# The last columns of a final RMSNorm: which engine multiplies, and where the inverse rms is read

## Chip, cores and metric

One core of a Trainium2 chip runs the whole program. The metric is the time of one execution on the device in microseconds. The program is written engine by engine: TensorE, VectorE, ScalarE, GpSimd and SyncE (SP, which issues transfers) each have their own list of instructions and meet through semaphores.

## The reference

The function is one inference step of two decoder layers over 520 tokens (512 of a prompt, 8 of a decode batch) with 1024 features. Each layer has a mixer and a SwiGLU feed-forward block, each with an RMSNorm ahead of it and a residual sum behind it. What matters here is the end: the last residual sum and the final norm.

```python
def rms_norm(x, gain=None):
    x32 = x.astype(jnp.float32)
    y = x32 * lax.rsqrt(jnp.mean(x32 * x32, axis=-1, keepdims=True) + EPS)
    if gain is not None:
        y = y * gain.astype(jnp.float32)
    return y.astype(x.dtype)
...
        x = x + swiglu(rms_norm(x, norm_ffn[i]), w_ffn_gate[i], w_ffn_up[i], w_ffn_down[i])
    return rms_norm(x, norm_final), jnp.stack(new_gla), jnp.stack(new_pool), jnp.stack(new_ret)
```

## The kernel before

Activations lie transposed: tile `x` has 128 partitions by 8 feature tiles by 520 token columns, so feature 128 m + p of a token is row p of tile m. Products with fp32 weights are made of three matmuls each (high times high, high times low, low times high parts), and weights stream in through two buffers. The order on each engine is written out by hand.

The mean over features runs over partitions. It is taken by TensorE: squares, summed over the tiles, are multiplied by a column of 1/1024 (`y_sum`, L1878), which gives a column of mean squares for each block of 128 tokens. ScalarE takes the root, VectorE the reciprocal (`rr`), and TensorE spreads it over all partitions by transposing a broadcast column (`y_spread`, L1890) into PSUM. The five blocks begin at tokens 0, 128, 256, 384 and 392; the last two overlap.

The final norm is done in two parts, `Y_PARTS` (L72). Part 0 is columns 0 to 255, part 1 columns 256 to 519. TensorE computes the last feature tile (tile 7) of the last product in two halves (L1897 to L1911); part 0 goes on beside the second half, part 1 begins when that half is done. `s_rr`, `s_bc` and `s_rstd` count the steps of these norms: reciprocal written, spread done, spread copied.

In both parts the steps are the same. VectorE adds the residual for tile 7 and squares it (`last_squares`, L1261). TensorE adds up the mean squares, ScalarE takes the root (L736, L740), VectorE the reciprocal (L1273), TensorE spreads it. ScalarE copies the spread from PSUM to `rstd` in SBUF: L738 in part 0, L742 and L743 in part 1. On that copy wait two engines. VectorE multiplies six of the eight tiles, `Y_DVE`, by their gain and `rstd` in one instruction each (L1276). GpSimd multiplies tiles 5 and 6, `Y_POOL` (L1386); their gain has been applied by ScalarE beforehand (L734, semaphore `s_xg`). SP stores two tiles at a time, in the order of `Y_STORES`, each when both tiles are written (L349 to L353).

```python
Y_DVE, Y_POOL, Y_STORES = (0, 1, 2, 3, 4, 7), (5, 6), ((0, 1), (5, 6), (2, 3), (4, 7))
...
                for m in Y_DVE:
                    dve.scalar_tensor_tensor(out=x[:, m, a:b], in0=x[:, m, a:b], scalar=gain(4, m), in1=rstd[:, a:b],
                                             op0=ALU.mult, op1=ALU.mult).then_inc(s_y, 1)
```

At the end SP waits for all stores (L355 to L359). The block of engines then closes; the instructions that close it (a DRAIN of each engine and a barrier between them) stand in the profile at L186, the line that opens the context, and those that open the program at L1986.

Of the kernel before, what the change touches and what calls it, by code (L numbers as in the profile page):

```python
# [26 lines left out]
ACT = mybir.ActivationFunctionType  # L27
ALU = mybir.AluOpType
ds = bass.ds

P = 128
DM, KT = 1024, 8
NP_, NS, T = 512, 8, 520
HT = T // 2
BLK = NP_ // P
# [32 lines left out]

Y_DVE, Y_POOL, Y_STORES = (0, 1, 2, 3, 4, 7), (5, 6), ((0, 1), (5, 6), (2, 3), (4, 7))
Y_AFTER = (4, 9)  # L70

Y_PARTS = ((0, 2 * P, (0, 1)), (2 * P, T, (2, 3, 4)))  # L72

# [5 lines left out]
DEC_AT = 3 * P  # L79
# [4 lines left out]
def build(nc, io):  # L84
# [3 lines left out]
    def fixed(name, shape, dt):  # L88
# [9 lines left out]
    x = fixed("x", [P, KT, T], F32)  # L98
    h = [fixed("h_hi", [P, KT, T], F32R), fixed("h_lo", [P, KT, T], F32R)]
    rstd, acc, sq, rs, t0, t1, t2, t3 = [fixed(n, [P, T], F32)  # L100
                                         for n in ("rstd", "acc", "sq", "rs", "t0", "t1", "t2", "t3")]
# [26 lines left out]
    states, _ = region("states", [P, 2, NCH, P], F32, o)  # L128
    ex, o = region("ex", [P, 2, T], F32, o3)
    kdtok, _ = region("kdtok", [P, BLK, 256], F32, o3)  # L130
# [3 lines left out]
    gsil, _ = region("gsil", [P, 4, T], F32, o)  # L134
# [51 lines left out]
    with ExitStack() as ctx:  # L186
# [93 lines left out]
        def gain(n, m):  # L280
            return vec[:, ds(V_GAIN + 8 * n + m, 1)]
# [5 lines left out]
        def _(sp):  # L287
# [55 lines left out]
            phase(C_OO, N_OO, io["w_oo"], W_FULL, 4)  # L343
            phase(C_F[1], N_F, io["w_f1"], W_FULL)
            phase(C_D[1], N_D, io["w_d1"], W_DOWN)
            for part, (a, b, _) in enumerate(Y_PARTS):
                for m0, m1 in Y_STORES:
                    if m1 in Y_POOL:
                        sp.wait_ge(s_yp, len(Y_POOL) * part + Y_POOL.index(m1) + 1)  # L349
                    else:  # L350
                        sp.wait_ge(s_y, len(Y_DVE) * part + Y_DVE.index(m1) + 1)
                    pair = slice(m0, m1 + 1, m1 - m0)
                    sp.dma_start(io["y"][:, pair, a:b], x[:, pair, a:b]).then_inc(s_yst, 16)  # L353

            sp.wait_ge(s_yst, 16 * KT)  # L355
            sp.wait_ge(s_es, 16 * 3)
# [6 lines left out]
        def _(act):  # L363
# [374 lines left out]
            act.activation(rstd[:, 0:2 * P], ax[2][:, 0:2 * P], ACT.Copy).then_inc(s_rstd, 1)  # L738
            act.wait_ge(s_ms, 6)
            act.activation(rt[:, 2:5], ax[0][:, 66:69], ACT.Sqrt, bias=eps[:, 0:1]).then_inc(s_rt, 1)  # L740
            act.wait_ge(s_bc, 6)
            act.activation(rstd[:, 2 * P:NP_], ax[1][:, 2 * P:NP_], ACT.Copy)  # L742
            act.activation(rstd[:, NP_:T], ax[0][:, DEC_AT + P - NS:DEC_AT + P], ACT.Copy).then_inc(s_rstd, 1)  # L743


        @block.vector
        def _(dve):
# [522 lines left out]
            for part, (a, b, blocks) in enumerate(Y_PARTS):  # L1270
                last_squares(part, HT * part, HT * part + HT)
                dve.wait_ge(s_rt, 5 + part)
                dve.reciprocal(rr[:, blocks[0]:blocks[-1] + 1], rt[:, blocks[0]:blocks[-1] + 1]).then_inc(s_rr, 1)  # L1273
                dve.wait_ge(s_rstd, 5 + part)
                for m in Y_DVE:
                    dve.scalar_tensor_tensor(out=x[:, m, a:b], in0=x[:, m, a:b], scalar=gain(4, m), in1=rstd[:, a:b],  # L1276
                                             op0=ALU.mult, op1=ALU.mult).then_inc(s_y, 1)


        @block.gpsimd  # L1280
        def _(pool):
# [98 lines left out]
                for m in range(KT if n == 3 else KT - 1):  # L1380
                    squares(n, m, (s_out, m0 + m + 1))
            pool.wait_ge(s_xg, len(Y_POOL))
            for part, (a, b, _) in enumerate(Y_PARTS):
                pool.wait_ge(s_rstd, 5 + part)
                for m in Y_POOL:
                    pool.tensor_tensor(x[:, m, a:b], x[:, m, a:b], rstd[:, a:b], ALU.mult).then_inc(s_yp, 1)  # L1386


        @block.tensor
        def _(pe):  # L1390
# [498 lines left out]

            def y_spread(part):  # L1890
                pe.wait_ge(s_rr, 5 + part)
                for i in Y_PARTS[part][2]:
                    dst = ax[2 - part][:, P * i:P * i + P] if i < BLK else ax[0][:, DEC_AT:DEC_AT + P]
                    ins = pe.transpose(dst, rr[:, i:i + 1].to_broadcast([P, P]), ident[:])
                ins.then_inc(s_bc, 1)

# [103 lines left out]
```

## Time and profile before

| | us |
|---|---|
| median of 3 runs | 1449.97 (1449.5 to 1450.01) |
| the profiled execution | 1446.39 |
| its span, first to last instruction | 1444.8 |
| TensorE busy | 1424.0 (99%) |
| VectorE busy | 698.6 (48%) |
| ScalarE busy | 471.2 (33%) |
| GpSimd busy | 148.0 (10%) |
| the last product's last matmul starts | 1432.62 |
| the last store is issued | 1440.26 |

All times inside the program are microseconds from the start of its first instruction, in the one profiled execution. The profiled execution's own time is 1.6 us above its span and 3.6 us below the median of the runs. Busy time does not count instructions that only wait, branch or issue transfers, and a chain of waits is followed back from the last instruction that does work.

### The profile page before, as it was taken

The page shows a single profiled execution, that of the slowest core. Times are in us where ns is not written, and L with a number is a line of the kernel's source. Part 1 is how long each engine was busy: PE and PEld are TensorE (multiplying, and loading weights), DVE is VectorE, ACT ScalarE, POOL GpSimd, SP SyncE. Part 2 cuts the span into 40 slices and gives each one's busy share as a digit, 9 for nine tenths or more (in the row PEclk, how much of TensorE's full clock was granted, in tenths as well). Part 3 has the DMA queues.
Part 4 walks back from the last instruction along what each step waited for, and adds up shares of the span by engine and source line. Part 5 has one row for each costly group of instructions (what it writes and reads, how often), then busy time and mean ns, then how long its engine had stood idle before and what let it go on. Part 6 is the DMA issues. An engine that isn't in the chain of part 4 may idle for free.

```text
span 1444.8 us, 27646 instructions
## 1 busy us (share of the span) xinstructions
PE 1424.0 (99%) x11649; PEld 1398.5 (97%) x11649; DVE 698.6 (48%) x854; ACT 471.2 (33%) x546; POOL 148.0 (10%) x170
## 2 busy tenths in 40 slices
PE   6999999999999999999999999999999999999997
PEld 6999999999999999999989989989999999999997
DVE  5675544444443334474574764874344444442323
ACT  5433332222222213244363462572232222221111
POOL 0011310000000112012011020112300000000221
PEclk9999999999999999999999999999999999999998
DMA  7221222222222223556264272552322222222221
GB/s 253 84 107 52 88 88 88 87 94 105 91 69 80 84 96 108 213 177 204 80 231 156 103 252 87 191 188 90 114 88 88 87 87 87 87 89 81 80 100 60
DMA packets 32487, 165.95 MB, mean 115 GB/s; under 512 B 3921, under 2 KB 6353, under 8 KB 20785
## 3 DMA queue, kind: packets, MB, share of 16 engines
q1 hardware_dynamic: 22048, 127.02, 25.2%
q0 software_dynamic: 10384, 38.16, 7.5%
q8 instruction: 40, 0.66, 0.2%
q14 instruction: 15, 0.11, 0.0%
HBM read 140.58 MB, written 24.59 MB: 114 GB/s over the span
## 4 chain that ended last, share of the span: by engine, by line
PE 98%; DVE 0%; POOL 0%; DMA 0%; ACT 0%; issue 0%; DVEq 0%; SPq 0%; ACTq 0%
PE ps L1403 86%; PE ax L1776 2%; PE ax L1785 2%; PE ax L1758 1%; PE ps L1904 1%; PE ps L1500 1%; PE ax L1422 1%; PE ax L1797 1%; PE ax L1706 1%; PE ax L1743 0%; PE ax L1429 0%; PE ps L1477 0%; DMA x<-in_x 0%; PE ax L1577 0%; PE ax L1766 0%; POOL acc L1295 0%
## 5 line engine op out<-in xcount | busy, mean ns | idle before, releaser
L1403 PE MATMUL ps<-h_hi,whi 128*128 128x260 f32 x2400 | 486.9, 284 | 0.6 <-DVE eq L766 0.6
L1403 PE MATMUL ps<-h_hi,wlo 128*128 128x260 f32 x2400 | 483.5, 283 | 0.0
L1403 PE MATMUL ps<-h_lo,whi 128*128 128x260 f32 x2400 | 482.6, 283 | 0.0
L1403 PEld LDWEIGHTS ps<-h_hi,whi 128*128 128x128 f32 x2400 | 371.2, 189 | 6.0 <-DVE rv L766 2.5
L369 ACT ACTIVATE whi<-raw 128x2048 fp32r<-128x2048 f32 (+1 forms) x119 | 210.6, 1770 | 490.5 <-PE ps L1403 482.2
L1403 PEld LDWEIGHTS ps<-h_hi,wlo 128*128 128x128 f32 x2400 | 369.9, 188 | 0.0
L1403 PEld LDWEIGHTS ps<-h_lo,whi 128*128 128x128 f32 x2400 | 369.1, 188 | 0.0
L750 DVE TENSOR_TENSOR wlo<-raw,whi 128x2048 fp32r<-128x2048 f32 (+1 forms) x119 | 254.3, 2137 | 130.3 <-ACT whi L369 130.1
L766 DVE TENSOR_TENSOR t<-ps,rstd 128x520 f32<-128x520 f32 x108 | 75.4, 698 | 272.2 <-PE ps L1403 267.5
L1403 PE MATMUL ps<-hid_hi,whi 128*128 128x260 f32 x660 | 133.2, 283 | 0.0
L1403 PE MATMUL ps<-hid_hi,wlo 128*128 128x260 f32 x660 | 132.7, 282 | 0.0
L1403 PE MATMUL ps<-hid_lo,whi 128*128 128x260 f32 x660 | 132.6, 282 | 0.0
L1403 PEld LDWEIGHTS ps<-hid_lo,whi 128*128 128x128 f32 x660 | 101.9, 188 | 0.0
L1403 PEld LDWEIGHTS ps<-hid_hi,wlo 128*128 128x128 f32 x660 | 101.7, 188 | 0.0
L1403 PEld LDWEIGHTS ps<-hid_hi,whi 128*128 128x128 f32 x660 | 101.6, 188 | 0.0
L516 ACT ACTIVATE t<-t 128x520 f32<-128x520 f32 x44 | 28.2, 641 | 171.9 <-DVE t L766 171.8
L766 DVE TENSOR_TENSOR x<-ps,x 128x520 f32 (+1 forms) x31 | 21.7, 700 | 120.0 <-PE ps L1403 119.8
L378 ACT ACTIVATE h_hi<-x,vec 128x520 fp32r<-128x520 f32 (+1 forms) x32 | 22.7, 725 | 125.1 <-DVE x L766 125.1
L1290 POOL TENSOR_TENSOR acc<-x 128x520 f32<-128x520 f32 x4 | 4.2, 1054 | 576.3 <-DVE x L766 537.7
L1071 DVE SCALAR_TENSOR_TENSOR sring<-ax,ks,sring 128x512 f32<-128x512 f32 x64 | 45.0, 745 | 25.6 <-PE ax L1797 25.6
L1293 POOL TENSOR_TENSOR sq<-x 128x520 f32<-128x520 f32 x27 | 28.4, 1054 | 241.6 <-DVE x L766 241.6
L1295 POOL TENSOR_TENSOR acc<-acc,sq 128x520 f32<-128x520 f32 x27 | 52.3, 1937 | 2.1
(279 smaller groups left out, 1515.1 us busy)
## 6 DMA issues: line engine op xcount, KB each, us to landing
raw<-in_w_f SPq DMA_DIRECT2D x44, 1024.0 KB, 4.7
raw<-in_w_oi SPq DMA_DIRECT2D x24, 1024.0 KB, 4.8
raw<-in_w_d SPq DMA_DIRECT2D x32, 704.0 KB, 4.0
sring<-in_ret_in POOLq DMA_DIRECT2D x32, 512.0 KB, 5.1
out_ret_s<-sring POOLq DMA_DIRECT2D x32, 512.0 KB, 3.8
raw<-in_w_oo SPq DMA_DIRECT2D x8, 1024.0 KB, 4.8
raw<-in_w_e SPq DMA_DIRECT2D x7, 1024.0 KB, 4.9
raw<-in_w_eo SPq DMA_DIRECT2D x4, 1024.0 KB, 4.9
```

Source lines behind the costliest of these rows:

```text
L369: act.activation(whi[slot][:, 0:size], raw[slot][:, 0:size], ACT.Copy).then_inc(s_whi, 1)
L378: act.activation(flat(h[0], m), flat(x, m), ACT.Copy, scale=gain(n, m)).then_inc(s_hhi, 1)
L516: act.activation(t1[:], t0[:], ACT.Silu).then_inc(s_sg, 1)
L750: dve.tensor_tensor(wlo[slot][:, 0:size], raw[slot][:, 0:size], whi[slot][:, 0:size].bitcast(F32), ALU.subtract).then_inc(s_wlo, 1)
L766: dve.tensor_tensor(out, ps[par][:, :, 0:HT], two(rstd) if other is None else other, op).then_inc(s_out, 1)
L1071: a = dve.scalar_tensor_tensor(out=sring[:, b % 4, t, :], in0=ax[2][:], scalar=ks[:, t, b:b + 1], in1=sring[:, b % 4, t, :], op0=ALU.mult, ...
L1293: pool.tensor_tensor(sq[:], x[:, m, :], x[:, m, :], ALU.mult).then_inc(s_sq, 1)
L1295: pool.tensor_tensor(acc[:], acc[:], sq[:], ALU.add).then_inc(s_acc, 1)
L1403: ins = pe.matmul(dst[t], lhs(a, kw), rhs[b][:, kx, HT * t:HT * t + HT], start=(first and n == 0 and q == 0), stop=(last and n == len(ks_) ...
L1422: ins = pe.matmul(ax[3][:, col + i:col + i + 1], src[:, a:a + P], ones[:, 0:1], start=True, stop=True)
L1776: ins = pe.matmul(ax[q % 2][:, P * j:NP_], v[:, j, P * q:P * q + P], p_[:, PROB_AT[j]:PROB_AT[j + 1]], start=(j == 0 and n == 0), stop=(j ...
L1785: ins = pe.matmul(ax[q][:], k[:, j, P * q:P * q + P], v[:, j, :], start=(j == 0 and n == 0), stop=(j == BLK - 1 and n == 2))
```

## The change

In part 1 all eight tiles are multiplied by VectorE. It reads the spread inverse rms in PSUM, where TensorE writes it; ScalarE's copy of part 1 and GpSimd's multiplies of part 1 go. Tiles 5 and 6, whose gain ScalarE has applied, are multiplied last, by a plain product of two tensors, and are stored last. The three blocks of part 1 are spread into one bank, `ax[1]`, so that its columns 0 to 263 are the tokens 256 to 519; the block of tokens 392 to 519 is written ahead of the block of tokens 384 to 511, which overlaps it. Part 0 stays as it is.

```diff
+Y_LAST = (0, 1, 2, 3, 4, 7, 5, 6)
+Y_LAST_STORES = ((0, 1), (2, 3), (4, 7), (5, 6))
...
-            for part, (a, b, _) in enumerate(Y_PARTS):
-                for m0, m1 in Y_STORES:
-                    if m1 in Y_POOL:
-                        sp.wait_ge(s_yp, len(Y_POOL) * part + Y_POOL.index(m1) + 1)
-                    else:
-                        sp.wait_ge(s_y, len(Y_DVE) * part + Y_DVE.index(m1) + 1)
-                    pair = slice(m0, m1 + 1, m1 - m0)
-                    sp.dma_start(io["y"][:, pair, a:b], x[:, pair, a:b]).then_inc(s_yst, 16)
+            def store_pair(m0, m1, a, b):
+                pair = slice(m0, m1 + 1, m1 - m0)
+                sp.dma_start(io["y"][:, pair, a:b], x[:, pair, a:b]).then_inc(s_yst, 16)
+
+            for m0, m1 in Y_STORES:
+                if m1 in Y_POOL:
+                    sp.wait_ge(s_yp, Y_POOL.index(m1) + 1)
+                else:
+                    sp.wait_ge(s_y, Y_DVE.index(m1) + 1)
+                store_pair(m0, m1, *Y_PARTS[0][:2])
+            for m0, m1 in Y_LAST_STORES:
+                sp.wait_ge(s_y, len(Y_DVE) + Y_LAST.index(m1) + 1)
+                store_pair(m0, m1, *Y_PARTS[1][:2])
...
-            act.wait_ge(s_bc, 6)
-            act.activation(rstd[:, 2 * P:NP_], ax[1][:, 2 * P:NP_], ACT.Copy)
-            act.activation(rstd[:, NP_:T], ax[0][:, DEC_AT + P - NS:DEC_AT + P], ACT.Copy).then_inc(s_rstd, 1)
...
-                dve.wait_ge(s_rstd, 5 + part)
-                for m in Y_DVE:
-                    dve.scalar_tensor_tensor(out=x[:, m, a:b], in0=x[:, m, a:b], scalar=gain(4, m), in1=rstd[:, a:b],
-                                             op0=ALU.mult, op1=ALU.mult).then_inc(s_y, 1)
+                if part == 0:
+                    dve.wait_ge(s_rstd, 5)
+                    spread_rstd = rstd[:, a:b]
+                else:
+                    dve.wait_ge(s_bc, 6)
+                    dve.wait_ge(s_xg, len(Y_POOL))
+                    spread_rstd = ax[1][:, 0:b - a]
+                for m in (Y_DVE, Y_LAST)[part]:
+                    if m in Y_POOL:
+                        a_ = dve.tensor_tensor(x[:, m, a:b], x[:, m, a:b], spread_rstd, ALU.mult)
+                    else:
+                        a_ = dve.scalar_tensor_tensor(out=x[:, m, a:b], in0=x[:, m, a:b], scalar=gain(4, m),
+                                                      in1=spread_rstd, op0=ALU.mult, op1=ALU.mult)
+                    a_.then_inc(s_y, 1)
...
-            for part, (a, b, _) in enumerate(Y_PARTS):
-                pool.wait_ge(s_rstd, 5 + part)
-                for m in Y_POOL:
-                    pool.tensor_tensor(x[:, m, a:b], x[:, m, a:b], rstd[:, a:b], ALU.mult).then_inc(s_yp, 1)
+            a, b, _ = Y_PARTS[0]
+            pool.wait_ge(s_rstd, 5)
+            for m in Y_POOL:
+                pool.tensor_tensor(x[:, m, a:b], x[:, m, a:b], rstd[:, a:b], ALU.mult).then_inc(s_yp, 1)
...
-                for i in Y_PARTS[part][2]:
-                    dst = ax[2 - part][:, P * i:P * i + P] if i < BLK else ax[0][:, DEC_AT:DEC_AT + P]
+                for i in ((0, 1), (2, 4, 3))[part]:
+                    dst = ax[2][:, P * i:P * i + P] if part == 0 else ax[1][:, BLOCKS[i] - 2 * P:BLOCKS[i] - P]
```

The last instructions of VectorE before, from the residual sum of part 1 on (`x_55` is `x`, `vec_68` holds the gains, `rstd_58` the copied spread; in brackets the semaphores that it waits for):

```order
L1264 TENSOR_TENSOR x_55<-ps0,x_55 128x260 [waits mtile_done]
L1268 TENSOR_TENSOR sq_60<-x_55 128x260 [waits squares_summed,last_x]
L1273 RECIPROCAL rr_71<-rt_70 128x3 [waits rms]
L1276 SCALAR_TENSOR_TENSOR x_55<-x_55,vec_68,rstd_58 128x264 [waits rstd_written]
L1276 SCALAR_TENSOR_TENSOR x_55<-x_55,vec_68,rstd_58 128x264 x5
```

The same place in the changed kernel, where `ax1` is the PSUM bank of the spread:

```order
L1269 TENSOR_TENSOR x_55<-ps0,x_55 128x260 [waits mtile_done]
L1273 TENSOR_TENSOR sq_60<-x_55 128x260 [waits squares_summed,last_x]
L1278 RECIPROCAL rr_71<-rt_70 128x3 [waits rms]
L1290 SCALAR_TENSOR_TENSOR x_55<-x_55,vec_68,ax1 128x264 [waits x_gained,rstd_spread]
L1290 SCALAR_TENSOR_TENSOR x_55<-x_55,vec_68,ax1 128x264 x5
L1288 TENSOR_TENSOR x_55<-x_55,ax1 128x264 x2
```

The multiplies now wait for TensorE's spread and no longer for ScalarE's copy, and two plain products stand behind the six.

The stores of SP before, four of part 0 and four of part 1, and the wait that closes its list:

```order
L353 DMA out_y<-x_55 128x2x256 [waits y_written]
L353 DMA out_y<-x_55 128x2x256 [waits y_written_by_gpsimd]
L353 DMA out_y<-x_55 128x2x256 [waits y_written] x2
L353 DMA out_y<-x_55 128x2x264 [waits y_written]
L353 DMA out_y<-x_55 128x2x264 [waits y_written_by_gpsimd]
L353 DMA out_y<-x_55 128x2x264 [waits y_written] x2
```

The same in the changed kernel:

```order
L351 DMA out_y<-x_55 128x2x256 [waits y_written]
L351 DMA out_y<-x_55 128x2x256 [waits y_written_by_gpsimd]
L351 DMA out_y<-x_55 128x2x256 [waits y_written] x2
L351 DMA out_y<-x_55 128x2x264 [waits y_written] x4
L189 UNCONDITIONAL_BRANCH [waits ret_dec_stored1,ret_dec_stored0,ret_dec_stored2,ret_state_stored,ret_dec_stored3,even_stores,y_stored]
```

All four stores of part 1 now follow VectorE's multiplies, the pair of GpSimd's former tiles last; the closing wait is the one of before.

## Rows read from the trace of the kernel before

**Rows 1.** The page: busy us and share by engine; the chain's shares.

```profile
PE 1424.0 (99%) x11649; PEld 1398.5 (97%) x11649; DVE 698.6 (48%) x854; ACT 471.2 (33%) x546; POOL 148.0 (10%) x170
...
PE 98%; DVE 0%; POOL 0%; DMA 0%; ACT 0%; issue 0%; DVEq 0%; SPq 0%; ACTq 0%
```

**Rows 2.** The chain in order of time, 1430 to 1446: start, us, what.

```profile
...
1435.29 0.86 PE ax L1894 x3
...
1436.17 0.38 ACT rstd L742
...
1438.62 1.62 DVE x L1276 x4
```

**Rows 3.** Instructions of closing line L186: ns min/median/max, first and last start.

```profile
L186 POOLq EVENT_SEMAPHORE  x2: 17/17/17, 1444.6 to 1444.7; - x2
...
L186 POOLq DRAIN  x1: 7877/7877/7877, 1436.7 to 1436.7; - x1
...
L186 SPq DRAIN  x1: 7/7/7, 1443.4 to 1443.4; - x1
```

**Rows 4.** Timeline of GpSimd, 1436.7 to 1438.3: start, us, what.

```profile
1436.70 0.74 POOL L1386 TENSOR_TENSOR x<-x,rstd 128x264 f32<-128x264 f32 x1 [5.70 <-ACT rstd L743]
1437.40 0.93 POOL L1386 TENSOR_TENSOR x<-x,rstd 128x264 f32<-128x264 f32 x1
```

**Rows 5.** The same view for opening line L1986: the DRAIN of GpSimd.

```profile
L1986 POOLq DRAIN  x1: 187/187/187, 0.6 to 0.6; - x1
```

**Rows 6.** Timeline of SP's queue: first and last of the final four stores.

```profile
1438.65 0.37 SPq L353 DMA_DIRECT2D out_y<-x  x1
...
1440.26 0.37 SPq L353 DMA_DIRECT2D out_y<-x  x1
```

**Rows 7.** DMA issues of these two stores: KB each, us from issue to landing.

```profile
out_y<-x SPq DMA_DIRECT2D x1, 264.0 KB, 2.2
...
out_y<-x SPq DMA_DIRECT2D x1, 264.0 KB, 3.0
```

**Rows 8.** Windows: us, busy (PE, PEld, DVE, ACT, POOL), clock, DMA share, GB/s.

```profile
1435.40:1435.60 0.20, 0.20 (x2) 0.20 (x3) 0.00 (x0) 0.00 (x0) 0.00 (x0) 0.50 0.07 20
1440.00:1440.50 0.50, 0.00 (x0) 0.00 (x0) 0.23 (x1) 0.00 (x0) 0.00 (x0) 0.50 1.06 355
1442.00:1442.50 0.50, 0.00 (x0) 0.00 (x0) 0.00 (x0) 0.00 (x0) 0.00 (x0) 0.50 0.98 359
```

**Rows 9.** Timeline of ScalarE: second gained tile, and the copy out of PSUM.

```profile
1420.47 0.73 ACT L734 ACTIVATE x<-x,vec 128x520 f32<-128x520 f32 x1 [0.99 <-POOL acc L1295]
...
1436.17 0.38 ACT L742 ACTIVATE rstd<-ax 128x256 f32<-128x256 f32 x1 [1.15 <-PE ax L1894]
```

**Rows 10.** Timeline of VectorE, 1436 to 1440: multiplies 1, 2, 3 and 6.

```profile
1436.66 1.07 DVE L1276 SCALAR_TENSOR_TENSOR x<-x,vec,rstd 128x264 f32<-128x264 f32 x1 [1.43 <-ACT rstd L743]
1437.65 0.96 DVE L1276 SCALAR_TENSOR_TENSOR x<-x,vec,rstd 128x264 f32<-128x264 f32 x1
1438.54 0.48 DVE L1276 SCALAR_TENSOR_TENSOR x<-x,vec,rstd 128x264 f32<-128x264 f32 x1
...
1439.75 0.48 DVE L1276 SCALAR_TENSOR_TENSOR x<-x,vec,rstd 128x264 f32<-128x264 f32 x1
```

**Rows 11.** VectorE's lines L958, L1079, L1268: ns min/median/max, starts, form.

```profile
L958 DVE SCALAR_TENSOR_TENSOR ev<-ev,vec,ax x4: 740/740/747, 137.1 to 144.7; 128x512 f32<-128x512 f32 x4
...
L1079 DVE SCALAR_TENSOR_TENSOR sq<-sring,qs,sq x8: 739/746/753, 636.7 to 946.0; 128x512 f32<-128x512 f32 x8
...
L1268 DVE TENSOR_TENSOR sq<-x x2: 428/428/428, 1424.4 to 1433.4; 128x260 f32<-128x260 f32 x2
```

**Rows 12.** Line L353 in the earlier part: issue ns, starts, us to landing.

```profile
L353 SPq DMA_DIRECT2D out_y<-x x4: 394/439/939, 1430.4 to 1432.7; - x4
...
DMA to landing us min/median/max: 2.8/3.3/3.5
```

**Rows 13.** Timeline of GpSimd, 1425 to 1432: its multiplies in the earlier part.

```profile
1429.15 1.85 POOL L1386 TENSOR_TENSOR x<-x,rstd 128x256 f32<-128x256 f32 x2 [8.72 <-ACT rstd L738]
```

## Prediction

> **What bounds the kernel now.** I read the page first, then the chain of waits in order of time, then the last 16 us engine by engine, and at the end the instructions of the line that closes the program. The page shows TensorE busy for 99% of the span and a chain that is 98% TensorE [rows 1]: nearly the whole kernel is a stream of matmuls, which this edit leaves alone. Only what lies behind the last product can move. The chain of waits shows that stretch [rows 2]: after the transposes of TensorE, which end at 1435.29 + 0.86 = 1436.15, comes ScalarE's copy, and then VectorE's multiplies to 1438.62 + 1.62 = 1440.24. There the chain stops, 4.6 us before the end of the span at 1444.8. A chain that stops early does not say what the end waited for, so I looked at the closing line.
>
> There every engine passes a DRAIN and meets the others at a barrier, of which GpSimd's two semaphore instructions, from 1444.6, are the last step before the release [rows 3]. SP is there early: its DRAIN takes 7 ns at 1443.4. GpSimd's DRAIN runs from 1436.7 for 7.88 us, to about 1444.55. Its last multiply ended at 1437.40 + 0.93 = 1438.33 [rows 4], so 6.2 us of the DRAIN lie behind all its work; the DRAIN at the start of the program took 187 ns in all [rows 5]. So I read **two arms** that run to the barrier:
>
> - the arm of SP: last store issued at 1440.26 [rows 6], landed 3.0 us later at 1443.26 [rows 7], SP's DRAIN at 1443.4;
> - the arm of GpSimd: last multiply 1438.33, plus 6.2 us, 1444.55.
>
> The second is later by some 1.1 us and sets the end. The profile's chain shows neither.
>
> A third thing is to be seen in the stores. The first of the four landed after 2.2 us, the last after 3.0 [rows 7]. From 1440.0 to 1442.5 the DMA engines were full (shares of 1.06 and 0.98) at about 355 GB/s [rows 8]. One store of 264 KB (270,336 bytes) takes 0.76 us at that rate, but the four were issued within 1.61 us [rows 6], so the last stood behind the others for 0.8 us.
>
> **The change part by part.** *The copies of ScalarE go.* L742 started at 1436.17 [rows 9], L743 followed it, and behind that VectorE started at 1436.66 [rows 10]. ScalarE started 0.02 us behind the transposes' end; VectorE now waits for the same event, with a second wait (the scaled tiles 5 and 6, ready since 1420.47 + 0.73 = 1421.2 [rows 9]) on the same instruction. I take 1436.2 for its start: 0.46 us earlier. The three transposes only change place and order in PSUM, so they cost what they did.
>
> *VectorE gets two tiles more and loses its neighbour.* Its first two multiplies took 1.07 and 0.96 us, the later ones 0.48, with starts 0.40 apart (1438.54 to 1439.75 in three steps) [rows 10]. The slow two are those that overlap GpSimd's multiplies, 1436.70 to 1438.33 [rows 4]. With GpSimd out of this part, I take 0.40 for each of the eight. The bounds are that 0.40 below and 1.0 (the distance of the first two starts) above; the lower is nearest, since nothing else runs beside the multiplies.
>
> *They read PSUM.* The same form, 128x512 with its second tensor in PSUM, took 740 to 747 ns at L958; with all tensors in SBUF it took 739 to 753 ns at L1079 [rows 11]. So I add nothing. The Trainium skill says otherwise (VectorE: DVE Perf Modes, "The TRN2 errata"): its table has 120 cycles of fixed cost for a PSUM source against 58 for SBUF. At its 0.96 GHz that is 0.065 us for each multiply, by my estimate 0.5 us for eight, and the sum below would give 1447.8; the two rows show no such difference, and I go by them.
>
> The last two multiplies are plain products of two tensors, which took 428 ns for 260 columns (L1268) [rows 11], 0.05 less than the scaled form. From the start of the last multiply to SP's issue it was 1440.26 - 1439.75 = 0.51 us [rows 6, 10], so now 0.46. The last issue comes at 1436.2 + 7 x 0.403 + 0.46 = 1439.48, against 1440.26: **0.78 us earlier**, though VectorE does a third more.
>
> *The stores.* They follow the second, fourth, sixth and eighth multiply, so they come 0.81 us apart where the DMA engines need 0.76. None stands behind another, and the last should land like the first did, in 2.2 us: at 1441.7, **1.56 us earlier** than 1443.26. Bounds: 2.2 below, and 3.5 above, what the last store of the earlier part took [rows 12]. There a DMA share of 0.07, about one engine of 16, was still at work at 1435.5 [rows 8], so one engine lagged behind the rest; in the last part the engines were full up to 1442.5, so I take 2.2. SP's own issues (0.37 us each in rows 6) fit between.
>
> *GpSimd's arm.* Its last multiply is now that of the earlier part, at 1429.15 + 1.85 = 1431.0 [rows 13]. Plus 6.2 us its DRAIN ends at 1437.2, 4.6 us ahead of SP. That is cover enough even if the DRAIN grew by half. ScalarE ends earlier too and was waited for by nobody else; what it saves beyond the 0.46 costs or gains nothing.
>
> **The sum.** SP's DRAIN then comes 0.15 us behind the last landing, at 1441.85; from there to the end I take 0.25, as from 1444.55 to 1444.8 before. The span ends at 1442.1 instead of 1444.8: **2.7 us less**, of which 1.56 is SP's arm and 1.13 the GpSimd arm that falls away. The profiled execution stood at 1446.39 us, 1.6 above its span, so it would be 1443.7. The median of the runs shown is 1449.97, 3.6 above the profiled execution, and I see nothing in the difference that the last 10 us would touch: 1449.97 - 2.7 = 1447.3 us. About 0.2% (2.9 us) is what a measurement of this kernel can tell from no change, so the forecast lies just inside it.
>
> **The rivals.** *GpSimd's DRAIN follows the stores, not its own work* (0.13). It ended 1.3 us behind the last landing, which could be a dependence and not a coincidence. Then it moves with the landing: 1441.7 + 1.3 + 0.25 = 1443.25, a gain of 1.55, 1448.4 us. For it: at the program's start the DRAIN ended within 0.2 us, so 6.2 us looks like a wait for something. Against it: GpSimd has no store in this stretch. The Trainium skill speaks for this rival (VectorE: DVE Perf Modes, "The DRAIN you can't avoid"): DRAINs of the preamble and postamble are some 12 ns long and constant on all engines. The traced 187 ns and 7.88 us of GpSimd differ from that, and no run here shows yet what fills them.
>
> *The last landing does not get shorter* (0.12). If it stays at 3.0, the end is 0.8 later than forecast: 1448.1; at 3.5 it is 1448.6. For it: the stores of the earlier part were spread over 2.3 us, wider than the 1.61 of the last part, and the last of them still took 3.5 [rows 12]. Against it: the full DMA engines explain the growth from 2.2 to 3.0 [rows 8].
>
> *PSUM costs something after all* (0.04). Each 0.1 us more for a multiply puts the end back by 0.8: 1448.1.
>
> *Slower: the eight multiplies in a row are slow* (0.02). If the 1.07 and 0.96 are not GpSimd's doing but what a multiply costs next to other traffic, or reading one PSUM bank costs as much, eight at 1.0 end with an issue at 1436.2 + 7.0 + 0.97 = 1444.2, a landing at 1446.4, a span of 1446.8: 1452.0 us. The point from which it is slower: the last landing would have to pass 1444.4, which is a spacing of 0.79 us against the 0.40 taken. The four undisturbed multiplies and L958 speak against it.
>
> *The change does not do what it says* (0.03). Whatever holds GpSimd's DRAIN may end at 1444.55 anyway, with the stores and the multiplies both off the path: 1450.0.
>
> **How the numbers follow.** The forecast has 0.66. Its own spread comes from the landing (2.2 to 2.5), the start and the spacing, some 0.4 us each way, and from the runs, whose lowest lies 0.5 below the median: 1446.5 to 1447.9. Beyond it the range takes in the two rivals of 0.13 and 0.12 up to 1448.8. Left out are no change, slower, and a faster tail, together under 0.2. Faster by over 0.2% needs 2.9 us or more, that is 0.2 us above my sum; a third of the forecast's chance reaches there, 0.22. Slower by over 0.2% gets 0.02, for what I have not thought of, since even the slow rival stays inside 2.9 us. The rest, 0.76, is within 0.2%.
>
> **What would show it.** Right: no ScalarE row between transposes and multiplies; eight multiplies some 0.40 apart from about 1436.2 on, none of them over 0.5 us; four stores landing in 2.2 to 2.5 us; GpSimd's DRAIN ending at about 1437, with its semaphore instructions close behind SP's DRAIN. (All these times are given as if the stream before them took as long as it did.) Wrong: a GpSimd DRAIN that still ends after SP's, multiplies of 0.55 us or more, a last landing of 3 us, or a first multiply that waits past the transposes.

## The result, and the profile after

| | kernel before | changed kernel |
|---|---|---|
| median of 20 runs each, same comparison | 1448.31 us | 1444.01 us |
| lowest to highest | 1446.07 to 1450.1 | 1443.84 to 1448.73 |
| the profiled execution | 1446.39 | 1443.84 |
| its span | 1444.8 | 1442.0 |

The ratio of the times is 0.998, with a 95% interval of 0.9973 to 0.9987: about 3 us faster. The forecast was 1447.3 us, with a range of 1446.5 to 1448.8. The measured median lies 2.5 us below that range.

One sight in the list of runs explains most of this. The runs of either kernel do not scatter around one value; they sit on levels. Of the 20 runs of before, eight are at 1446.07 to 1446.35, two at 1447.07 and 1447.13, ten at 1449.48 to 1450.1. Of the changed kernel's, twelve are at 1443.84 to 1444.06, three at 1444.65 to 1444.9, five at 1447.29 to 1448.73. The three runs that were known ahead of the prediction (1449.5 to 1450.01) were all on the upper level, while the profiled execution was near the lower one. Lower against lower, the change saves about 2.3 us (1446.2 to 1443.9); profile against profile, 2.55; span against span, 2.8, where 2.7 was forecast.

**The tail.** The chain of waits of the changed kernel, in order of time (start, us, what), answers to [rows 2]:

```profile
1435.37 0.66 PE ax L1909 x3
1436.03 0.03 issue
1436.05 0.49 DVE x L1290
```

Between transposes and multiplies there is no ScalarE row any more: 0.03 us from their end to the first multiply, where it was 0.51 (1436.66 - 1436.15) before [rows 2, 10]. VectorE's two lines of multiplies, from the view of lines of 1436 to 1440 (busy us, mean ns of one, idle before), and its timeline:

```profile
L1290 DVE SCALAR_TENSOR_TENSOR x<-x,vec,ax 128x264 f32<-128x264 f32 x6 | 2.5, 485 | 0.7 <-PE ax L1909 0.7
L1288 DVE TENSOR_TENSOR x<-x,ax 128x264 f32<-128x264 f32 x2 | 0.8, 422 | 0.0
```

```profile
1436.05 2.49 DVE L1290 SCALAR_TENSOR_TENSOR x<-x,vec,ax 128x264 f32<-128x264 f32 x6 [0.74 <-PE ax L1909]
1438.45 0.76 DVE L1288 TENSOR_TENSOR x<-x,ax 128x264 f32<-128x264 f32 x2
```

Six multiplies that read PSUM take 485 ns each and start 0.40 apart (1438.45 - 1436.05 over six). The undisturbed ones from SBUF took 480 ns at the same distance [rows 10]. Eight now need less time, from the first start to the last end, than six did beside GpSimd: 1439.2 - 1436.05 = 3.2 us against 1440.24 - 1436.66 = 3.6.

The instructions of the closing line (ns min/median/max, first and last start) answer to [rows 3], and GpSimd's last work, in its timeline, to [rows 4, 13]:

```profile
L189 POOLq EVENT_SEMAPHORE  x2: 17/17/17, 1441.8 to 1441.9; - x2
L189 POOLq DRAIN  x1: 8063/8063/8063, 1429.2 to 1429.2; - x1
...
L189 SPq DRAIN  x1: 7/7/7, 1441.7 to 1441.7; - x1
```

```profile
1429.23 1.85 POOL L1401 TENSOR_TENSOR x<-x,rstd 128x256 f32<-128x256 f32 x2 [8.72 <-ACT rstd L746]
```

GpSimd's DRAIN now ends at 1429.24 + 8.06 = 1437.30, which is 6.22 us behind its last multiply (1431.08), as it was before. SP's DRAIN, at 1441.74, is the last to end, and the barrier follows at once. The stores (SP's timeline; KB each and us from issue to landing of the first and the last) answer to [rows 6, 7]:

```profile
1436.97 0.37 SPq L351 DMA_DIRECT2D out_y<-x  x1
...
1439.24 0.37 SPq L351 DMA_DIRECT2D out_y<-x  x1
```

```profile
out_y<-x SPq DMA_DIRECT2D x1, 264.0 KB, 2.2
...
out_y<-x SPq DMA_DIRECT2D x1, 264.0 KB, 2.3
```

The last landing comes at 1441.56, some 1.7 us earlier than before. The DMA engines are full from 1438.0 to 1441.0 (window: us, busy of PE, PEld, DVE, ACT, POOL, then clock, DMA share, GB/s), as they were before [rows 8]:

```profile
1438.00:1441.00 3.00, 0.00 (x0) 0.00 (x0) 1.22 (x4) 0.00 (x0) 0.00 (x0) 0.50 1.00 342
```

**A ruler for what follows.** The granted clock's history shifts the whole stream of matmuls by microseconds from run to run (the first experiment shows it). So the experiments are read by the *tail*: the time from the start of VectorE's last residual sum (1433.02 in the changed kernel, 1432.94 before) to the end of the span. It is 8.94 us after and 11.83 us before. Times "into the tail" count from that start.

### The profile page after: what moved, and what is told of

Its sections match the earlier page's. It is cut to its first block, busy times and chain, and to the rows that moved or that the text cites. A ratio compares the mean times of both kernels' runs of the same rounds, so it can differ in the third digit from the quotient of the medians.

```text
span 1442.0 us, 27645 instructions
## 1 busy us (share of the span) xinstructions
PE 1423.9 (99%) x11649; PEld 1398.4 (97%) x11649; DVE 698.5 (48%) x856; ACT 470.7 (33%) x544; POOL 146.4 (10%) x168
## 4 chain that ended last, share of the span: by engine, by line
PE 98%; DVE 0%; POOL 0%; DMA 0%; ACT 0%; issue 0%; DVEq 0%; SPq 0%; ACTq 0%
PE ps L1418 86%; PE ax L1791 2%; PE ax L1800 2%; PE ax L1773 1%; PE ps L1919 1%; PE ps L1515 1%; PE ax L1437 1%; PE ax L1812 1%; PE ax L1721 1%; PE ax L1758 0%; PE ax L1444 0%; PE ps L1492 0%; DMA x<-in_x 0%; PE ax L1592 0%; PE ax L1781 0%; POOL acc L1310 0%
```

## Experiments

Edits are shown against the changed kernel, if nothing else is said. Where one execution is named, its time carries whatever level it fell on, and the tail is what counts.

### The parts of the change

**The change again, and the kernel before again** (no edit).

> The changed kernel again, for its times beside those of the kernel before on one chip. Theory (the change takes 2.9 us off the tail and touches nothing ahead of it; the two levels of the times, some 3.5 us apart, are the same in both kernels): lower level against lower level, and upper against upper, the changed kernel is 2.3 to 2.9 us shorter; a run in the upper level has the granted clock rise later at the start. Rival (the change also moves runs from one level to the other): the share of runs in the upper level differs clearly between the kernels.

> The kernel before, once more, for a profile. Theory: if the run is near 1449.7 us, the granted clock falls near 130 us for about 7 to 10 us; if it is near 1446.2, it does not. Rival: a run near 1449.7 without that fall. The tail is 11.6 to 11.9 us in either case.

The kernel before, again: 1446.35 us, a tail of 11.83, as in the first profile, and no fall of the granted clock near 130 us. The changed kernel, again: 1447.09 us median of 12 runs (four at 1443.78 to 1443.98, eight at 1447.02 to 1448.7), against 1449.4 for before in that comparison; ratio 0.9984 (0.9973 to 0.9995). The profiled execution was one of the eight, 1447.96, and yet its tail was 8.84. So the 4.1 us between this execution and the 1443.84 are not in the last 12 us. They are early, in the granted clock. Windows of this run (us, busy of PE, PEld, DVE, ACT, POOL, then clock, DMA share, GB/s):

```profile
125.00:130.00 5.00, 5.00 (x46) 5.00 (x45) 0.76 (x1) 1.81 (x2) 2.02 (x2) 1.00 0.09 38
...
132.00:140.00 8.00, 8.00 (x38) 8.00 (x39) 0.98 (x2) 1.97 (x3) 0.00 (x0) 0.50 0.01 2
```

The same windows of the execution at 1443.84:

```profile
125.00:130.00 5.00, 5.00 (x45) 4.97 (x43) 0.76 (x1) 2.35 (x3) 2.57 (x3) 1.00 0.21 85
...
132.00:140.00 8.00, 8.00 (x71) 8.00 (x71) 3.75 (x8) 2.84 (x4) 0.00 (x0) 1.00 0.01 3
```

In the first, TensorE is busy throughout and starts 38 matmuls in 8 us; in the second, 71. The clock fell from 2.4 to 1.2 GHz at 130.40 us and stayed there for 10.24 us, which costs about 5.1 us of TensorE's time; it had risen 1.38 us earlier at the start (14.35 against 15.73), not later as was expected of an upper run, worth 0.7. That leaves 4.4, and VectorE's last residual sum started at 1437.19 instead of 1433.02, 4.2 later.

**ScalarE's copy kept, GpSimd left out.**

```diff
+            act.wait_ge(s_bc, 6)
+            act.activation(rstd[:, 2 * P:T], ax[1][:, 0:T - 2 * P], ACT.Copy).then_inc(s_rstd, 1)
...
-                    dve.wait_ge(s_bc, 6)
+                    dve.wait_ge(s_rstd, 6)
-                    spread_rstd = ax[1][:, 0:b - a]
+                    spread_rstd = rstd[:, a:b]
```

> GpSimd's part of the change alone: VectorE multiplies all eight tiles, but ScalarE's copy of the spread stays, and VectorE reads it in SBUF. Theory (three gains that add up: GpSimd's DRAIN off the path 1.1, the earlier and less crowded stores 1.3, the copy 0.45): the tail is 9.4 us, against 8.9 of the changed kernel and 11.8 before; multiplies 0.40 apart. Rival (reading PSUM carries most of the gain): the tail is 10.5 us or more.

Measured: tail 9.28 against 8.84 for the change again, both with the transposes at 2.4 GHz; median 1447.52 of 12 runs, ratio 0.9985 (0.9974 to 0.9996). The multiplies from SBUF took 484 to 492 ns and started 0.40 to 0.41 apart, as from PSUM. So the copy is worth 0.44 us, where 0.45 was expected, and reading PSUM costs nothing that can be seen.

**GpSimd's multiplies back, from a copy of their own; VectorE's six read PSUM.** TensorE writes the spread a second time, into `ax[2]`; ScalarE copies that for GpSimd.

```diff
+            act.wait_ge(s_bc, 7)
+            act.activation(rstd[:, 2 * P:T], ax[2][:, 0:T - 2 * P], ACT.Copy).then_inc(s_rstd, 1)
...
+            pool.wait_ge(s_rstd, 6)
+            for m in Y_POOL:
+                pool.tensor_tensor(x[:, m, a:b], x[:, m, a:b], rstd[:, a:b], ALU.mult).then_inc(s_yp, 1)
...
-                for m in (Y_DVE, Y_LAST)[part]:
+                for m in Y_DVE:
```

> The changed kernel, with GpSimd multiplying tiles 5 and 6 again from a copy of the spread in SBUF (spread a second time into another bank for that copy), while VectorE multiplies its six tiles with the spread read in PSUM. Theory (VectorE's multiplies were slow beside GpSimd because both of VectorE's tensors and GpSimd's came from SBUF): all six take about 0.48 us although GpSimd multiplies beside them. Rival (any work of GpSimd on SBUF slows VectorE): the two or three that overlap GpSimd's take about 1.0 us. In both cases GpSimd's last multiply ends about 5.9 us into the tail, its DRAIN 6.2 us later sets the end, and the tail is about 12.3 us.

Measured: tail 11.60, 1449.94 us (one execution, with the early fall of the clock). The tail was to be 12.3; GpSimd's multiplies were quicker than I had assumed. The timelines of VectorE and GpSimd:

```profile
1439.40 2.49 DVE L1295 SCALAR_TENSOR_TENSOR x<-x,vec,ax 128x264 f32<-128x264 f32 x6 [0.64 <-PE ax L1918]
```

```profile
1440.19 1.44 POOL L1410 TENSOR_TENSOR x<-x,rstd 128x264 f32<-128x264 f32 x2 [5.65 <-ACT rstd L753]
```

GpSimd's and VectorE's overlap from 1440.19 to 1441.63, and VectorE's six still take 2.49 us, as they do alone. Before, with `rstd` in SBUF, its two multiplies beside GpSimd took 1.07 and 0.96 [rows 10], and GpSimd's second took 0.93 [rows 4]; here GpSimd's take 0.74 each. So the slowing is GpSimd's doing, but only where both of VectorE's tensors lie in SBUF. The Trainium skill says the same (SBUF — State Buffer, "Who interferes with whom"): a VectorE instruction with two SBUF inputs contends with a GpSimd instruction that reads SBUF, one with a single SBUF input does not. The trace agrees: 1.07 us in the one case, 0.49 in the other. GpSimd's DRAIN again ended 6.22 us behind its last multiply and set the end. With the two multiplies left to GpSimd, reading PSUM thus won nothing in this form: a tail of 11.60, against 11.52 of the kernel before at the same clock (its warm-up run, below). Part of that is the edit's own cost: behind the second spread GpSimd's first multiply started at 3.72 into the tail instead of 3.45. By my estimate from these two starts, a spread that did not have to be written twice would have given about 11.3.

### What fills GpSimd's DRAIN

**A small piece of work for GpSimd, late** (four columns of a scratch tile, behind VectorE's fourth multiply).

```diff
+            pool.wait_ge(s_y, len(Y_DVE) + 4)
+            pool.memset(rt[:, 16:20], 0.0)
```

> The changed kernel, with one small memset (128x4) of GpSimd behind VectorE's fourth multiply of the last part, on columns nobody reads. The tail is measured from the start of the last residual sum of VectorE to the end of the span: 11.83 us before, 8.94 us in the changed kernel. Theory (GpSimd's closing DRAIN takes 6.2 us behind its own last work): the memset starts about 4.8 us into the tail, the DRAIN ends 6.2 us behind it and sets the end, so the tail is about 11.3 us. Rival (the DRAIN ends with the stores, 1.3 us behind the last landing, or is only long because GpSimd has multiplies late): the tail stays at 8.9 to 10.2 us.

Measured: tail 11.21 (1447.23 us, one execution). The closing line, and GpSimd's timeline:

```profile
L189 POOLq DRAIN  x1: 6323/6323/6323, 1438.8 to 1438.8; - x1
...
L189 SPq DRAIN  x1: 7/7/7, 1442.8 to 1442.8; - x1
```

```profile
1438.82 0.11 POOL L1403 MEMSET rt<- 128x4 f32 x1 [6.61 <-DVE x L1290]
```

A memset of 0.11 us puts the end back by 2.4 us (11.21 against 8.84 of the change again, both with the transposes at 2.4 GHz): SP is at its DRAIN at 1442.8, GpSimd's ends at 1445.1, 6.2 us behind the memset. The DRAIN follows GpSimd's own last work, not the stores, which stood where they stood in the changed kernel.

**32 more transfers issued by GpSimd**, of 4 KB each, between two of its squares in the middle of the program.

```diff
+                    for k in range(32):
+                        pool.dma_start(rt[:, 8:16], io["vec"][:, 0:8]).then_inc(s_xtra, 16)
+                        pool.wait_ge(s_xtra, 16 * (k + 1))
```

> The changed kernel, with 32 more small loads (4 KB each) issued by GpSimd one after the other, long before the end, into columns nobody reads. GpSimd issues 75 transfers without them. Theory (the closing DRAIN goes through the transfers that GpSimd has issued): it grows from 6.2 us behind the last work to 6.2 x 107 / 75 = 8.9 us. Rival (the DRAIN has a fixed length): 6.2 us. In both cases it ends ahead of the last landing, and the tail stays at 8.9 us.

Measured: tail 8.85, unchanged (1444.84 us, one execution). GpSimd's DRAIN in the closing line, and its last work:

```profile
L189 POOLq DRAIN  x1: 10447/10447/10447, 1430.6 to 1430.6; - x1
```

```profile
1430.63 1.63 POOL L1406 TENSOR_TENSOR x<-x,rstd 128x256 f32<-128x256 f32 x2 [9.03 <-ACT rstd L747]
```

It ends 8.83 us behind the last multiply instead of 6.22. GpSimd issues 75 transfers in the changed kernel and 107 here, and its list of instructions is otherwise the same: 6.22 / 75 = 0.083 us and 8.83 / 107 = 0.083 us for each, and 2.61 / 32 = 0.082 between the two. The last of them was issued at 956 us in the changed kernel, at 1145 here, so they had long landed, and the added 4 KB cost as much as the others, most of them of 512 KB. So, as far as two counts can show it, the length of the DRAIN at the end goes with the number of transfers that GpSimd issued in the whole program. What it does there, the trace does not show.

### SP's arm

**The last four stores held until six multiplies are done,** so that they are issued in a burst, as before.

```diff
+            sp.wait_ge(s_y, len(Y_DVE) + 6)
             for m0, m1 in Y_LAST_STORES:
```

> The changed kernel, with SP holding all four stores of the last part until the sixth multiply is done, so that they are issued within about 1.5 us of each other as before. Theory (the last landing is late because the DMA engines are full with the stores ahead of it): the landings come 0.75 to 0.8 us apart, the last one about 3.2 us behind its issue, and the tail grows from 8.9 to about 10.5 us. Rival (the time from issue to landing does not depend on the spacing): the last store is issued 0.8 us later than in the changed kernel, lands 2.3 us behind that, and the tail is about 9.7 us.

Measured: tail 10.51, as expected (1445.26 us, one execution). The issues came at 5.54, 5.95, 6.47 and 7.01 into the tail, the landings at 7.76, 8.57, 9.36 and 10.12: 0.8 apart, whatever the issues do, and the last 3.11 us behind its issue against 2.31 when they are spread. That is the wait behind the stores ahead of it.

**The last pair stored in two single stores.** The first goes out a multiply earlier, and the last is half as large.

```diff
...
+            for m in Y_POOL:
+                sp.wait_ge(s_y, len(Y_DVE) + Y_LAST.index(m) + 1)
+                sp.dma_start(io["y"][:, m:m + 1, a:b], x[:, m:m + 1, a:b]).then_inc(s_yst, 16)
...
```

> The changed kernel, with the last pair of tiles stored one by one, so that the store behind the last multiply has 132 KB and not 264. Theory (behind its issue a store pays its own transfer, 0.76 us for 264 KB): it lands 0.3 to 0.4 us sooner behind its issue, and the tail is 8.5 to 8.6 us. Rival (the time to landing is a fixed one, or the additional store delays the last): 8.9 us or more.

A miss: no gain. Tail 8.84, as for the change again, where 8.5 to 8.6 was expected; median 1447.35 of 12 runs, ratio 0.9986 (0.9974 to 0.9997). The first single store took 0.48 us to issue, where an issue with time around it takes 0.37, and the second went out at 6.38 into the tail, where the whole pair went out at 6.12. It landed 2.07 us behind its issue instead of 2.33, at 8.45, which is when the pair landed in the change again. That SP's own time for the issue holds the second one back, as the rival above has it, is not shown, and the run with two queues below speaks against it. The last three landings came at 7.69, 8.07 and 8.45, 0.38 apart, which is what 132 KB (135,168 bytes) take at 355 GB/s [rows 8], and the DMA engines were full up to half a microsecond before the last of them (window, columns as above):

```profile
1441.40:1444.40 3.00, 0.00 (x0) 0.00 (x0) 1.20 (x4) 0.00 (x0) 0.00 (x0) 0.50 0.99 341
```

So the single stores stood behind the transfers ahead of them, and dividing the last pair leaves the DMA engines the same bytes to move.

### The clock, and matmuls ahead of the first product

**Matmuls on zeros ahead of the first product** (the first product begins at about 10 us; TensorE has nothing to do until then). The idea was to have TensorE at work, so that the clock is up by the first product, and to see whether the early fall then goes away.

```diff
...
+            pool.memset(evtok[:, 0, 0:256], 0.0).then_inc(s_warm, 1)
...
+                pe.wait_ge(s_warm, 1)
+                for _ in range(N_WARM):
+                    pe.matmul(ps[1][:, 1, 0:256], evtok[:, 0, 0:P], evtok[:, 0, 0:256], start=True, stop=True)
```

with `N_WARM = 9`.

> The changed kernel, with nine matmuls on zeros ahead of the first product, while TensorE waits for the first weights; nobody reads what they write. In the changed kernel's profile TensorE had its first matmul at 10.4 us and the granted clock rose at 15.7 us. Theory (the two levels of the times are two places of that rise): the clock is up when the first product begins, the span is 1.5 to 2.3 us shorter than 1442.0, and no run lies 3 us above the others. Rival (the levels come from later in the program): the levels stay 3.5 us apart.

Measured: 1442.97 us median of 6 runs (1441.88 to 1443.69), ratio 0.996 (0.9946 to 0.9974), and none of the six on an upper level. The span of the profiled execution (1443.69) was only 0.2 us shorter than 1442.0, where 1.5 to 2.3 was expected: its clock rose at 4.40 us, fell again at 11.23, and rose at 14.64. To learn whether the missing upper level was more than luck, it ran again, and beside it the kernel before with the same edit:

> The changed kernel with nine matmuls ahead of the first product once more, for the comparison with the kernel before that has the same nine. Theory: all runs within 2 us of each other, 1442 to 1444 us. Rival (the absence of the upper level in six runs was luck): some runs lie 3 us above.

> The kernel before, with the same nine matmuls on zeros ahead of the first product. Theory (the fall of the granted clock near 130 us makes the upper level, in both kernels alike, and the change is worth its tail of 2.6 to 2.9 us): the runs lose their upper level, and lie 2.6 to 2.9 us above those of the changed kernel with the same nine matmuls, at 1444.5 to 1446.5 us. Rival (the levels are the kernel's own): runs 3.5 us apart as without them.

Both missed. The changed kernel with nine matmuls: 1443.97 us median of 12 (1441.81 to 1447.37, three above 1446.9), ratio 0.9979 (0.9968 to 0.9989). The kernel before with them: 1449.02 median of 12 (1444.69 to 1451.28), ratio 1.0007 (0.9996 to 1.0018), its profile with a fall at 128.54 for 10.24 us. So the warm-up does not remove the fall. What it does give is the start, where the clock was up. A window of the run at 1441.98, columns as above:

```profile
10.00:15.00 5.00, 4.67 (x39) 4.67 (x40) 4.52 (x7) 5.00 (x9) 0.00 (x0) 1.00 1.05 421
```

and of the changed kernel without it, at 1443.84:

```profile
10.00:15.00 5.00, 4.67 (x21) 4.67 (x22) 4.52 (x7) 5.00 (x9) 0.00 (x0) 1.00 1.06 424
```

39 matmuls against 21 start in the five microseconds from 10 on. (The clock column of the second says 1.00 although its matmuls run at half speed: no change of the clock had been recorded there yet. The rise of the clock to 2.4 GHz is recorded at 15.73 us, in the run with warm-up at 6.54.) The lowest run is 2.0 us below that of the changed kernel (1441.81 against 1443.84), and that of the kernel before with the same edit 1.4 below its own (1444.69 against 1446.07).

**Sixteen such matmuls, and the last store alone from ScalarE's queue,** to give the last store its own issuer.

```diff
...
+            sp.wait_ge(s_y, len(Y_DVE) + 7)
+            sp.dma_start(io["y"][:, m:m + 1, a:b], x[:, m:m + 1, a:b]).then_inc(s_yst, 16)
...
+            act.wait_ge(s_y, len(Y_DVE) + 8)
+            act.dma_start(io["y"][:, m:m + 1, a:b], x[:, m:m + 1, a:b]).then_inc(s_yst, 16)
...
```

> The changed kernel with sixteen matmuls on zeros ahead of the first product (nine of them ended at 7.1 us, and the clock fell again at 11.2), and the last pair of tiles stored one by one, the last of all from ScalarE's queue, so that SP's issue of the one before does not hold it. Theory: no fall of the clock near 11 us, a first product at the full clock (1.5 us less than with nine), the last store issued with the last multiply's end and landed 2.07 us behind it, a tail of 8.6 us; the median is 1440 to 1441.5 us. Rival (a clock that rises early falls later, or ScalarE's queue is slower): no better than the 1443.0 with nine matmuls.

Measured: 1442.97 us median of 12 (nine at 1442.13 to 1443.35, three at 1446.84 to 1447.73), ratio 0.9973 (0.9962 to 0.9984). The median missed the 1440 to 1441.5 expected, and so did the tail: 9.20 against 9.19 with nine matmuls and SP's stores, where 8.6 was expected. ScalarE issued the last store 0.45 us behind the start of the last multiply, where SP had done it after 0.71 (the single stores above). Yet from that start to the landing it was 2.78 us in both runs. The last three landings were again 0.38 apart (8.04, 8.43 and 8.81), and the share of the DMA engines was 0.99 from 1436.4 to 1439.2. So the issue of the last store does not set its landing here; the bytes ahead of it do.

By lowest runs, the changed kernel gains 1.7 us with sixteen such matmuls and 2.0 with nine. By medians no gain is shown: the ratios to the kernel before are 0.9973 and 0.9979, with intervals that overlap that of the change without them (0.998), and the six runs at 0.996 did not come out so again.

**The change by equal clocks.** At the transposes the clock was 2.4 GHz in some runs, 1.2 in others. Among tails of the first kind, before and after compare as 11.52 and 8.84 (the warm-up run of before, the change again): 2.68 us. Among the second kind, 11.83 and 9.19 (before; the warm-up run of the change): 2.64 us.

## Why the prediction was wrong, point by point

**The step that failed is the base of the sum:** "The median of the runs shown is 1449.97, 3.6 above the profiled execution, and I see nothing in the difference that the last 10 us would touch: 1449.97 - 2.7 = 1447.3 us", and with it the spread, "whose lowest lies 0.5 below the median". The difference indeed does not touch the tail. But it is no constant offset that can be carried over: it is the distance between two levels of the same program, about 3.5 us apart in both kernels, and three runs happened to fall on the upper one. In the comparison most runs of the changed kernel fell on the lower one (12 of 20, against 8 of 20 of before). The sum's own figure for the profiled execution, 1443.7, was 0.1 from the 1443.84 measured, and partly by luck: the span fell by 2.8 us instead of 2.7, and 0.26 us were given back outside it (below). On which side of the range the median came out was a matter of the levels too: in the later comparison the changed kernel's median was 1447.09, inside the range. The profiled execution, 3.6 us below a narrow group of three, was the sign I passed over: a range that held both levels would have begun at about 1443.7.

**What the levels are.** Every profiled execution on an upper level, of whichever kernel, shows the granted clock at 1.2 GHz for 6.8 to 10.2 us, beginning between 128.5 and 132.4 us; those on the lower level have no such stretch there. Two have 3.4 us of it, from 134 us on: that with 32 more transfers (1444.84, between the levels) and that with the late memset (1447.23, with a tail 2.4 us longer). No upper execution of the kernel before itself was profiled; its warm-up version (1448.88) stands in for it. Why the clock falls there in some executions stays open: TensorE was busy in the windows before it, and the same work went by without a fall in other executions. Two things stand in the traces beside it, and neither is shown to be the cause. Groups of one-column matmuls run at that point of the program (from 126.76, 128.59 and 130.44 us in the execution at 1447.96). And in the ten profiled executions without matmuls ahead of the first product, the fall goes with the rise at the start: the four without a fall had their rise at 15.38 to 15.73 us, the six with one at 13.13 to 14.69 or at 16.37. Whether the change alters how often it happens is not settled either: 5 of 20 runs in one comparison and 8 of 12 in another were on the upper level, and of before 10 of 20 and 15 of 29. The Trainium skill (TensorE: Matmul & The Clock Gate, "Part 1: The HAM clock gate") tells of the rise at the start that it differs between runs of one kernel. The traces agree, with a wider spread than the half microsecond either way that the section gives: 14.35 and 15.73 us in the changed kernel.

**GpSimd's DRAIN behind its own last work, 6.2 us:** right, shown by the late memset, and its cause is narrowed to the number of its transfers. That settles the first rival, which had the DRAIN follow the stores. The rule quoted for it (the Trainium skill, VectorE: DVE Perf Modes, "The DRAIN you can't avoid", some 12 ns and constant) does not hold here for GpSimd: 8.06 us, and longer with more transfers; the measurement decides.

**First multiply at 1436.2:** it came at 1436.05, 0.15 better. The transposes took 0.66 instead of 0.86 us, because the clock fell 0.31 us later (1435.68 against 1435.37), which is no doing of the edit: with the clock still up they took 0.54 us in either kernel (the warm-up run of before, the change again).

**Eight multiplies 0.40 apart, PSUM free:** right, 0.400 for the scaled ones, and 485 ns against 480. The plain products were better than taken, 0.34 apart. The table of the Trainium skill that I weighed (VectorE: DVE Perf Modes, "The TRN2 errata"), with 120 against 58 cycles of fixed cost, would by my estimate have made each 0.065 us longer; 485 ns here against 484 to 492 with the copy kept in SBUF do not show it, and the measurement decides.

**Last store issued 0.78 us earlier:** 1.02 (1439.24 against 1440.26), from the two terms above; 0.89 at equal clock (6.12 into the tail in the change again, 7.02 in the warm-up run of before).

**Landing in 2.2 us instead of 3.0:** 2.3, so most of it. The held stores show the reason given, a store that stands behind others, and the rival of an unchanged landing falls. But this term and the one above are not two gains. In all 14 profiled executions the last store of part 1 landed 2.36 to 2.43 us behind the landing of the first, whether their issues were spread over 1.5 us or 2.5, and the first landed 2.2 us behind its issue. So how soon the last of them was issued did not matter in these runs. What SP's arm gains is the earlier *first* store: issued at 3.84 into the tail instead of 5.40 at equal clock, because the first two multiplies start earlier and no longer take about 1 us each. That the prediction's two terms add up to nearly the same is no proof of its account: it had no store standing behind another, and the last one was issued 0.68 us behind the third and landed 0.77 behind it.

**The sum, 2.7:** 2.64 to 2.68 by tails of equal clock. Its two parts hold too: at 2.4 GHz SP's DRAIN came 1.53 us earlier (8.63 against 10.16 into the tail, 1.56 forecast), and before, GpSimd's DRAIN had ended 1.13 behind SP's, as forecast. But 0.26 us of it is given back where I did not look: around the span. The profiled execution's own time is 1.62 us above its span in all three profiles of programs built on the kernel before, and 1.87 to 1.93 in all eleven built on the change. What that is, no view of the trace shows. So 2.4 are left, near what the lower levels show (2.3).

**Slower, and no effect:** the run with GpSimd back and the profile after speak against both; no multiply took over 0.5 us, and the end moved with SP's arm.

## What to carry to other kernels

List the single runs before subtracting from their median: where a profiled execution stands several us outside a narrow group, look at the granted clock over the span, and forecast on the level of the profile or give the range both. An engine that has long finished can set the end by its closing DRAIN: read the closing line, and keep GpSimd's last work early if GpSimd has issued many transfers. A producer's result in PSUM can be read in place by several multiplies, which here saved the copy's 0.44 us and takes VectorE out of GpSimd's way. The four stores here kept the DMA engines full (shares of 0.99 to 1.00), and the last landed 4.6 us behind the issue of the first; dividing the last store or giving it a queue of its own won nothing. Whether a smaller or earlier first store would shorten the tail was not tried.

## What was unexpected in the hardware

- GpSimd's closing DRAIN lasts 6.2 us behind its last work with 75 transfers issued by it, 8.8 us with 107: some 0.08 us for each, by these two counts, for 4 KB as for mostly 512 KB, and hundreds of microseconds after the last of them.
- A granted clock at half for 3.4 to 10.2 us near 130 us, in some executions of a stream in which TensorE is busy throughout.
- VectorE's multiply beside GpSimd: 1.07 us with both tensors in SBUF, 0.49 us with one of them in PSUM.
- From the landing of the first store of part 1 to that of the last, 2.36 to 2.43 us in every profiled execution, however the stores were spread, divided or queued.
- 0.26 us more between the span and the execution's time in every version of the changed kernel.
